# Where the two halves of a split product are added: a swap product on the gate, none on the up side, and a turn by two stacked identities

## What was changed

The right half of the 128x128 constant becomes the other swap: `swap` moves the lower half up and the upper half down, so after `add_gate` both halves of the gate bank hold the sum. The up bank is not summed: `keep_up` (28 copies on ACT) and `add_up` (28 products on PE) go, with their semaphores. `silu_s` and `gated_s` work on all 128 rows as before; the upper half of `e_act` is then silu(gate) times the high tokens' up, the lower half silu(gate) times the low tokens' up. `turn_s` becomes a true float32 product of all 128 rows of `e_act` with `fold`, two 64x64 identities on top of each other, which turns and adds the halves. `final_gain` now lies over `fold`, and its fetch waits for the last turn.

```diff
-        u_low = sb("u_low", [P, 2, 512], F32R, where=summed)
+        fold = sb("fold", [P, HALF], where=summed)
...
-            sp.wait_ge(up_added, PAIRS * EC)
+            sp.wait_ge(f_tp, PAIRS * len(TOGETHER))
...
-            pool.tensor_copy(shift[:, 0:HALF], ident[:, HALF:P]).then_inc(shift_ready, 1)
-            pool.tensor_scalar(shift[:, HALF:P], ident[:, HALF:P], 0.0, None, ALU.mult).then_inc(shift_ready, 1)
+            pool.tensor_copy(swap[:, 0:HALF], ident[:, HALF:P]).then_inc(shift_ready, 1)
+            pool.tensor_copy(swap[:, HALF:P], ident[:, 0:HALF]).then_inc(shift_ready, 1)
+            pool.tensor_tensor(fold[:, :], ident[:, 0:HALF], ident[:, HALF:P], ALU.add).then_inc(shift_ready, 1)
...
-                def keep_up(q, s, a):
-                    used((q, "S", "up", s, 2 * len(TOGETHER[s]) - 1))
-                    act_e.activation(u_low[:, a, :], bank[2 + a][:, :], ACT.Copy).then_inc(up_kept, 1)
...
-                    dve.wait_ge(up_added, p * EC + (c + 1))
+                    dve.wait_ge(split_used, S0 + number[p, "S", "up", s, 2 * len(TOGETHER[s]) - 1] + 1)
...
-                        mm(bank[a][:, :], shift[:, :], g_low[:, a, :], start=False, stop=True,
+                        mm(bank[a][:, :], swap[:, :], g_low[:, a, :], start=False, stop=True,
...
-                        pe.wait_ge(up_kept, p * EC + (c + 1))
-                        mm(bank[2 + a][:, :], shift[:, :], u_low[:, a, :], start=False, stop=True,
-                           skip_group_check=True).then_inc(up_added, 1)
...
-                            last = pe.transpose(bank[2][:, o:o + HALF], e_act[0:HALF, a, t * P:(t + 1) * P],
-                                                ident[0:HALF, 0:HALF])
+                            last = mm(bank[2][:, o:o + HALF], e_act[:, a, t * P:(t + 1) * P], fold[:, :],
+                                      start=(a, t) == (0, 0), stop=True, skip_group_check=True)
```

More of the change, by code:

```diff
@@ L288, in trunk_kernel @@
         chunked = sb("chunked", [P, T])
-        shift = sb("shift", [P, P], F32R)
+        swap = sb("swap", [P, P], F32R)
         slot_no = sb("slot_no", [P, P])
@@ L428, in trunk_kernel @@
         place_done = sem("place_done"); order_ready = sem("order_ready"); shift_ready = sem("shift_ready")
-        gate_kept = sem("gate_kept"); up_kept = sem("up_kept"); gate_added = sem("gate_added"); up_added = sem("up_added"); fsilu = sem("fsilu")
+        gate_kept = sem("gate_kept"); gate_added = sem("gate_added"); fsilu = sem("fsilu")
         fact_done = sem("fact_done"); f_tp = sem("f_tp"); fhi_done = sem("fhi_done"); flo_done = sem("flo_done")
@@ L1016, in pair @@
                         keep_gate(FINAL, 0)
-                    if mine and key == ("L", "down") and i == 3:
-                        keep_up(p, s, 0)
-                        keep_up(p, s, 1)
                     if u == (p, "L", "gate", 0, 1) and p > 0:
-                        keep_up(p - 1, FINAL, 0)
                         silu_s(p - 1, FINAL, 0)
@@ L1045, in pair @@
                     if u == last_downs[0]:
-                        keep_up(p, FINAL, 0)
                         silu_s(p, FINAL, 0)
@@ L2364, in add_gate @@
                         pe.wait_ge(gate_kept, p * EC + (c + 1))
-                        mm(bank[a][:, :], shift[:, :], g_low[:, a, :], start=False, stop=True,
+                        mm(bank[a][:, :], swap[:, :], g_low[:, a, :], start=False, stop=True,
                            skip_group_check=True).then_inc(gate_added, 1)
-                def add_up(s):
-                    for a, c in enumerate(TOGETHER[s]):
-                        pe.wait_ge(up_kept, p * EC + (c + 1))
-                        mm(bank[2 + a][:, :], shift[:, :], u_low[:, a, :], start=False, stop=True,
-                           skip_group_check=True).then_inc(up_added, 1)
                 def turn_s(q, s):
@@ L2493, in pair @@
                             gather_s(p + 1)
-                        if i == (0 if s == FINAL else 1):
-                            add_up(s)
                         if (s, i) == (0, 2):
@@ L2510, in _ @@
             gather_l(0, 1)
-            pe.wait_ge(shift_ready, 2)
+            pe.wait_ge(shift_ready, 3)
             for p in range(PAIRS):
```

## What the kernel has to compute

```python
def swiglu(x, w_gate, w_up, w_down):
    return (jax.nn.silu(x @ w_gate) * (x @ w_up)) @ w_down

for e in range(N_EXPERTS):
    out = out + combine[:, e:e + 1] * swiglu(t, w_gate[e], w_up[e], w_down[e])
```

## Baseline

| | |
|---|---|
| median of 3 runs | 1387.57 us (1387.31 to 1388.45) |
| the profiled execution, its own time | 1388.89 us |
| its span, first to last instruction | 1387.1 us |
| mean granted clock of PE | 0.984 |
| busy: PE, DVE, ACT, POOL | 96%, 90%, 69%, 10% of the span |
| moved from memory | 464.9 MB, 336 GB/s over the span |

### Profiler output for the unedited kernel

How to read it: one execution, slowest core, us unless ns; L and a number is a source line. 1 busy time by engine, 2 the same in 40 slices (tenths; PEclk the granted TensorE clock), 3 DMA queues, 4 the chain that set the end, 5 groups by cost and what they waited for, 6 DMA issues and landing times.

```text
span 1387.1 us, 17800 instructions
## 1 busy us (share of the span) xinstructions
PE 1329.7 (96%) x6825; PEld 1108.7 (80%) x6825; DVE 1246.6 (90%) x1070; ACT 958.0 (69%) x899; POOL 137.5 (10%) x134
## 2 busy tenths in 40 slices
PE   4989899999999899999999999999999999999995
PEld 4968799998987788878888888788888888888883
DVE  6897998987757689999999999999999998999996
ACT  5356443333536478788888797888797887888884
POOL 4099200000039000000000000000000000000000
PEclk9999999999899999999999999999999999999998
DMA  9961789986563249999999999999999999999992
GB/s 356 372 250 52 274 314 335 337 304 230 182 224 134 92 165 409 411 398 415 400 412 408 385 413 413 408 404 415 394 400 412 407 406 411 400 391 414 412 402 112
DMA packets 140434, 467.14 MB, mean 337 GB/s; under 512 B 8734, under 2 KB 10940, under 8 KB 126012
## 3 DMA queue, kind: packets, MB, share of 16 engines
q1 hardware_dynamic: 139856, 465.90, 87.3%
q10 hardware_dynamic: 492, 0.08, 0.0%
HBM read 464.90 MB, written 1.05 MB: 336 GB/s over the span
## 4 chain that ended last, share of the span: by engine, by line
PE 83%; DVE 10%; DMA 2%; ACT 2%; issue 2%; SPq 0%; DVEq 0%; ACTq 0%
PE bank L2331 7%; PE bank L2332 7%; PE bank L2336 7%; PE bank L2348 7%; PE bank L2344 7%; PE bank L1865 6%; PE bank L1866 6%; PE bank L1867 6%; PE bank L2393 4%; PE bank L2400 3%; PE bank L2395 3%; PE bank L2411 3%; PE bank L2416 3%; DVE w_lo L1483 2%; DVE ring_sum L1216 1%
## 5 line engine op out<-in xcount | busy, mean ns | idle before, releaser
L1483 DVE TENSOR_TENSOR w_lo<-raw,w_hi 128x2048 fp32r<-128x2048 f32 x202 | 455.9, 2284 | 15.9 <-ACT w_hi L693 15.6
L693 ACT ACTIVATE w_hi<-raw 128x2048 fp32r<-128x2048 f32 x202 | 385.2, 1921 | 74.6 <-PE bank L2336 36.0
L669 ACT ACTIVATE w_hi<-raw 128x2048 fp32r<-128x2048 f32 (+1 forms) x54 | 102.2, 1894 | 116.7 <-PE bank L1867 97.3
L1483 DVE TENSOR_TENSOR fifth_lo<-raw,fifth_hi 128x2048 fp32r<-128x2048 f32 x67 | 153.1, 2284 | 5.8 <-ACT fifth_hi L693 5.7
L1483 DVE TENSOR_TENSOR more_lo<-raw,more_hi 128x2048 fp32r<-128x2048 f32 x67 | 153.0, 2284 | 5.0 <-ACT more_hi L693 4.9
L1127 DVE TENSOR_TENSOR w_lo<-raw,w_hi 128x2048 fp32r<-128x2048 f32 (+1 forms) x54 | 122.8, 2279 | 25.2 <-ACT w_hi L669 25.0
L693 ACT ACTIVATE fifth_hi<-raw 128x2048 fp32r<-128x2048 f32 x67 | 128.7, 1921 | 23.4 <-PE bank L2336 12.2
L693 ACT ACTIVATE more_hi<-raw 128x2048 fp32r<-128x2048 f32 x67 | 128.7, 1921 | 20.7 <-PE bank L2336 10.8
L1865 PE MATMUL bank<-h_hi,w_hi 128*128 128x256 f32 x448 | 128.5, 287 | 0.8 <-DVE gate_m L1194 0.8
L1866 PE MATMUL bank<-h_lo,w_hi 128*128 128x256 f32 x448 | 127.0, 283 | 0.0
L1867 PE MATMUL bank<-h_hi,w_lo 128*128 128x256 f32 x448 | 126.9, 283 | 0.0
(11 more groups left out here) (375 smaller groups left out, 2752.6 us busy)
## 6 DMA issues: line engine op xcount, KB each, us to landing
raw<-in_w_ex_gate SPq DMA_DIRECT2D x112, 1024.0 KB, 9.2
raw<-in_w_ex_up SPq DMA_DIRECT2D x112, 1024.0 KB, 10.2
raw<-in_w_ex_down SPq DMA_DIRECT2D x112, 1024.0 KB, 10.0
raw<-in_w_ada SPq DMA_DIRECT2D x48, 1024.0 KB, 6.9
raw<-in_w_in SPq DMA_DIRECT2D x12, 1024.0 KB, 9.3
raw<-in_w_ff_gate SPq DMA_DIRECT2D x10, 1024.0 KB, 6.5
raw<-in_w_ff_up SPq DMA_DIRECT2D x10, 1024.0 KB, 6.8
raw<-in_w_ff_down SPq DMA_DIRECT2D x10, 1024.0 KB, 6.6
```

Source lines behind the costliest of these rows:

```text
L669: act_e.activation(w_hi[:, s % SPLIT, 0:words], raw[:, n % RAW, 0:words], ACT.Copy).then_inc(hi_done, 1)
L693: act_e.activation(dst, raw[:, (N0 + n) % RAW, :], ACT.Copy).then_inc(hi_done, 1)
L1483: dve.tensor_tensor(lo, raw[:, (N0 + n) % RAW, :], hi.bitcast(F32), ALU.subtract).then_inc(lo_done, 1)
```

## Timing with the edit

About level: a run takes 0.37% more time than it did.

The changed kernel takes **1394.14 us** (median of 5 runs, 1394.07 to 1394.77). The kernel before, run beside it, took 1388.45 us (5 runs, 1387.31 to 1389.18); the ratio is 1.0037, 95% interval 1.0025 to 1.0049. So the change costs 5.7 us, where 5.6 were forecast. The time itself was forecast at 1393.2 us, from a median of 1387.57; 0.9 us of the difference to 1394.14 is the kernel before, whose median over five runs is 1388.45. The profiled execution took 1394.27 us, span 1392.5.

What follows compares the result with a forecast made beforehand. PE's unbroken starts were taken to bound the expert stage: +12.57 us for fold turns, -6.53 for removed products and -0.48 given back at the end make +5.6 us, so 1393.2 us from 1387.57, range 1391.0 to 1397.5.

Steps and rivals of the forecast that it cites:

- PE's starts are the pace: Expert stage: PE has no wait for 836 us, so each product added or removed counts at its spacing, 0.2333 us per 512-column product.
- The price of the fold product: Turns: two rows of 0.1117 us per product, so 1.787 us for eight and 0.893 for four, +12.57 us in all.
- toll at a turn: Rival at the turns: the fold's weight loads stall as the transpositions' did, +5.2 us, 1398.4 us; chance 0.08.
- The rival of one instruction per product: Rival at the turns: a fold product is one instruction of 0.108 us, giving about 1380.7 us; chance 0.06.
- Removed products: Expert stage on PE: 28 up-sum products of 512 columns go, -6.53 us, all in the path.
- ScalarE's relief at nothing: Expert stage on ACT: 28 copies go, some 16 us of busy time, counted as no gain since PE does not wait for ACT.
- No new wait from the later turn: After each turn: ACT's line 964 waits up to 0.94 us longer, but PE gets no new wait.
- the tight place in the narrow up units: Near 660 us: VectorE's low parts reach PE's weight loads with a cushion of about 0.1 us, set anew after each turn.
- the lateness reached it, as that rival had it: Rival in the narrow stretch: a turn's 0.94 us delay reaches VectorE's low parts and starves PE, +9 us, 1402; chance 0.05.
- The end: From 1312 us to the kept gate's wait, transfers set the pace, so the 1.40 us wait shrinks and gives back 0.48 us.
- the two up sums and the one turn counted there: Last stretch: a turn of eight adds 0.944 us, two removed up sums take 0.467, netting the 0.48 us given back.
- the pair distance: One whole pair in the expert stage: 219.2 us instead of 217.70, 1.51 us longer.

Runs made afterwards that it cites:

- experiment 1: Kernel before, up sum kept, with only its turn made the true fp32 product of all 128 rows; 1399.79 us beside 1389.54, ratio 1.0075.
- experiment 2: Changed kernel turned by the old 64-row transpositions, so only the up sum's removal remains (low tokens' part left out); 1384.51 us beside 1389.54, ratio 0.997.
- experiment 3: Changed kernel with ScalarE's 28 copies of the up bank put back, read by nobody; ratio to the kernel before 1.0041.
- Experiment 4: Changed kernel with 12 unread VectorE sums added after low parts of second narrow up units; ratio to the kernel before 1.0049.
- experiment 6: Kernel before with only the last kept gate copied one unit earlier on ScalarE; ratio 1.0001.
- second form: Changed kernel with all 128 rows transposed instead, ScalarE moving one half to SBUF and VectorE adding the other; 1385.75 us beside 1389.3, ratio 0.9972.

## Looking back

### Why the prediction was right

The mechanism and the sizes were right, and the time lies inside the range. Point by point, by its own steps:

- **PE's starts are the pace.** Shown by experiments 1 and 2: +3.13 and -1.63 us a pair against 3.14 and 1.63, added and removed work alike to the hundredth, though VectorE is 96% busy and the DMA share 1.02.
- **The price of the fold product.** 0.1117 us per row and two rows per product, from the twin in the gather, gave turns of 1.787 and 0.893 us; they measured 1.793 and 0.893. There is no toll at a turn: that rival fell with the weight loads' idle time, which vanished with the transpositions. The rival of one instruction per product fell with the 224 rows. (The Trainium skill gives four passes for true fp32 in "FP8 and Floating Point Precision", TensorE Precision Notes; the estimate from it for 64 columns, 0.107 us, is half of the 0.223 measured.)
- **Removed products** 6.53 us: 7 x 0.2333 = 1.633 a pair, measured 1.63 alone.
- **ScalarE's relief at nothing**: shown by experiment 3, for copies of 448 columns. The busy time that it gets back was 12.6 us, not some 16, which the sum does not use.
- **No new wait from the later turn**: the tight place in the narrow up units has the same 0.3 us waits of the weight loads as before, and line 965's wait grew by 8.1 us without a follower. Experiment 4 shows that the cushion there is real: had the lateness reached it, as that rival had it, it would have shown at once.
- **The end.** Forecast: the gate's wait of 1.40 falls by 0.48; it fell by 0.60, and B above gives back 0.40 of the 1.58 that the prices add. The size is right here. The reason given was that transfers pace this stretch from 1312 us on; experiment 6, where that wait's removal brings 0.3 us instead of 1.3, speaks for the reason and not for the place where the stretch begins. In experiment 1, B gives back 1.50 us and not 0.94, and in experiment 2 it gives back 1.84 of 1.87 us and not 0.47. So the feed of the last pair follows PE far less than the prediction had it, and that the two up sums and the one turn counted there came out nearly right for the whole change is in part luck. How far back the stretch reaches was not tried and stays open.

The sum was 5.6 us against 5.7 measured, whose interval in us is 3.5 to 6.8; the pair distance, 1.51 forecast and 1.51 found, is the sharper test, and so is the stage as a whole in the two profiles, +5.74.

### What to carry to other kernels

Before costing a new form of an instruction, look for its twin elsewhere in the same trace and count its rows: here 32 rows for 16 products in the source told that a true fp32 product is two instructions, and with that doing the addition "for free" in a turn cost twice what it saved. Where one engine has no hole for 800 us, its work is counted at the spacing of starts, whatever the shares of the other engines say; but each of them can still have one place in the cycle where its room is a tenth of a us, so added work goes where an engine catches up (wide stretch), not where it falls behind (narrow stretch). And the last cycle is not like the others: here it gave nothing back for 1.87 us of removed work, so check the end by itself. At differences of a few us, compare stretches between two marks in the profiles as well as whole times: the profiles of five of these kernels have some 1.6 us less at the very end, which no edit was meant to give.

### What the runs showed of the hardware that was not expected

- A row of a true fp32 product costs nearly the same with 64 columns moving (0.112 us) and with 128. The gather of wide tokens in the kernel before has 16 rows; from their start to the second group of products after them, with four products of 0.2333 between, it is 703.59 - 700.87 = 2.72 us, less 0.933 is 1.787, 0.112 each, by the way that the prediction took for 64 columns (timeline of PE):

```profile
700.87 1.95 PE L2273 MATMUL bank<-sel,y 128*128 128x128 f32 x16
702.57 1.18 PE L2344 MATMUL bank<-more_hi,gs_pack 128*128 128x512 f32 x4
703.59 1.10 PE L2348 MATMUL bank<-more_lo,gs_pack 128*128 128x512 f32 x4
```

  So half the columns do not make it cheaper. A transposition of 64 rows costs 0.065, one of 128 rows 0.108; the former has 0.323 us at each turn besides, which neither the fp32 product nor the latter pays (in the second form turns of four and eight cost 0.443 and 0.883 us, 0.110 each). The weights of all three have 128 columns, so these alone do not set the price; whether the rows of the weights or the columns moving make the 64-row form cheaper, no run separates.
- A reduction from PSUM that adds two halves, 256 values written and 512 read in each partition, took 683 ns, where an add of 256 from PSUM and SBUF took 419.
- In the second form PE waited 1.9 us twice, before 1353.17 and before 1361.56, and was then granted 0.72 over 12 us, a mean between the levels of 1.2 and 2.4 GHz: between 1369.98 and 1372.11 its 512-column products began 0.43 us apart, against 0.23 before and after. In experiment 2, with waits of 1.9 and 1.0 us at the same places, the granted clock from 1362 to 1368 us was 1.00, and in experiment 4, with waits of 0.9 and 2.3 us alone, it was 0.79 from 1374 to 1382. So these waits do not tell when the clock falls.
